# One decoder layer on eight cores: the own products' transfers and queues in another order, halo scales from a table, the mixers' 256 steps from one written order

## What was changed

In the projection stage:

- the sums of squares of the halo rows are no longer made: four transfers of 512 KB (`load_rows`, two in the last of the eight chunks and two behind it), their four squares on ScalarE and two root computations on GpSimd go; the halo tiles are among the sixteen prefix tiles, so their scales are picked out of `rstd` by a 0/1 table (`halo_pick`, a product and a reduction on VectorE);
- SyncE issues weight blocks `NKEY + 3` and `NKEY + 4` ahead of the tables, `NKEY + 5` ahead of the window weights and without the wait for own squares, and `NKEY + 7` ahead of the second part of the compressed keys' data; masks and block rows load one chunk later;
- the queries' squares, sums and power (`q_sq`, `q_ssq`, `q_rstd`) come earlier on ScalarE, VectorE and GpSimd; GpSimd splits `NKEY + 6` behind the queries' power and `NKEY + 7` straight after it; VectorE normalises queries before it splits `NKEY + 7`; the swish comes behind one more of the convolution's fills.

In the mixers, the merged list of steps is replaced by a string of 256 letters (`ORDER`), each of which takes the next step of one of 28 streams. The steps themselves stay the same.

```diff
--- before.py
+++ after.py
@@ -69,6 +69,11 @@
 def own_rows(core):
     return np.concatenate([np.arange(t * P, (t + 1) * P) for t in own_tiles(core)])
+def halo_tiles(core):
+    return [max(t - HALO_TILES + n, 0) for t in own_tiles(core) for n in range(HALO_TILES)]
...
@@ -203,6 +208,9 @@
...
         KH = OWN_TILES * GROUPS
+        PICKS = 2 * HALO_TILES
+        at = BANK // 2
+        halo_pick = spare[:, at:at + PICKS * 2 * NC].rearrange("p (h t) -> p h t", h=PICKS)
         k_raw = m.sb("k_raw", [P, KH, HEAD])
...
@@ -407,17 +416,21 @@
...
             sp.dma_start(kept.conv_flag[:, :], a["conv_flag"]).then_inc(consts_in, 16)
+            sp.dma_start(spare[:, at:at + PICKS * 2 * NC], a["halo_pick"][0].partition_broadcast(P))\
...
-            sp.dma_start(raw_masks, a["masks"]).then_inc(masks_in, 16)
             for n in range(NC):
                 load_x(n + 1)
-                load_rows(2 * n + 2)
-                load_rows(2 * n + 3)
+                if n < NC - 1:
+                    load_rows(2 * n + 2)
+                    load_rows(2 * n + 3)
+                if n == 1:
+                    sp.dma_start(raw_masks, a["masks"]).then_inc(masks_in, 16)
...
@@ -426,9 +439,8 @@
             store_kv(NC - 1)
             load_w(NKEY + 1)
             load_x(NC + 1)
-            load_rows(2 * NC + 2)
-            load_rows(2 * NC + 3)
+            load_w(NKEY + 3)
+            load_w(NKEY + 4)
             for i in range(OWN_TILES):
...
@@ -437,21 +449,19 @@
...
             sp.dma_start(kept.row_decay[:, :], a["row_decay"]).then_inc(tables_in, 16)
             sp.dma_start(kept.q_gains[:, :], a["nsa_q_norm"][0].partition_broadcast(P)).then_inc(tables_in, 16)
+            load_w(NKEY + 5)
             windows.load_weights(sp, a)
-            load_w(NKEY + 3)
-            load_w(NKEY + 4)
             for b in range(2):
                 sp.wait_ge(kv_stored[b], 16 * NC // 2)
             sp.wait_ge(x_lo_done, 2 * NX)
-            sp.wait_ge(squared, 2 * NX)
+            sp.wait_ge(squared, 2 * NC)
             sp.wait_ge(state_used, PREFIX_TILES)
-            load_w(NKEY + 5)
             windows.load_kv(sp, a, kv_scratch, 0)
             load_w(NKEY + 6)
+            load_w(NKEY + 7)
             windows.load_kv(sp, a, kv_scratch, 1)
-            load_w(NKEY + 7)
             sp.wait_ge(tables_in, 16 * (2 * OWN_TILES + 2))
...
@@ -515,27 +525,28 @@
             link(nc.gpsimd.memset(kept.ka_s[MAX_ROW:MAX_ROW + 1, :, :].bitcast(F32), 1.0))
             link(nc.gpsimd.memset(kept.ka_w[MAX_ROW:MAX_ROW + 1, :, :].bitcast(F32), 1.0))
             for n in range(NC):
-                root(n + 1)
-                if n == OWN_STEP:
+                if n < OWN_STEP:
+                    root(n + 1)
+                else:
                     w_low(NKEY)
                 key_root(n, KH)
                 for t in range(2 * n, min(2 * n + 2, PREFIX_TILES)):
                     rotate(t)
             w_low(NKEY + 1)
             w_low(NKEY + 2)
-            root(NC + 1)
             w_low(NKEY + 3)
             w_low(NKEY + 4)
+            w_low(NKEY + 5)
             key_root(NC, WH)
-            w_low(NKEY + 5)
-            w_low(NKEY + 6)
             pool.wait_ge(q_summed_up, 1)
             link(nc.gpsimd.tensor_scalar(q_mean[:, :], q_ssq[:, :], 1.0 / HEAD, EPS, ALU.mult, ALU.add))
             nc.gpsimd.tensor_tensor(q_rstd[:, :], q_mean[:, :], neg_half[:, :], ALU.pow).then_inc(q_powered, 1)
+            w_low(NKEY + 6)
             w_low(NKEY + 7)
             pool.wait_ge(tables_in, 16 * (2 * OWN_TILES + 2))
             pool.wait_ge(own_read["act"], 3)
...
                     key_high(n - 1)
-                square(2 * n + 2)
-                if n == OWN_STEP:
+                if n < OWN_STEP:
+                    square(2 * n + 2)
+                else:
                     w_high(NKEY)
                 if n >= 1:
                     key_copies(n - 1)
                 take_ret(2 * n)
-                square(2 * n + 3)
+                if n < OWN_STEP:
+                    square(2 * n + 3)
                 if n == OWN_STEP:
                     w_high(NKEY + 1)
                 take_ret(2 * n + 1)
@@ -666,17 +679,21 @@
             nc.scalar.copy(third[1][:, :, WB:], gate_lo[:, :, :].bitcast(F32)).then_inc(gates_placed, 1)
             x_high(NC + 1)
             key_copies(OWN_STEP)
-            square(2 * NC + 2)
-            square(2 * NC + 3)
             taken = [f for f in range(len(FILLS)) if FILLS[f][2] == "act"]
             take_own(taken[0])
             w_high(NKEY + 3)
             take_own(taken[1])
+            act.wait_ge(own_read["act"], 2)
+            nc.scalar.activation(q_sq.rearrange("p (t h) d -> p t (h d)", t=OWN_TILES),
+                                 kept.z_own[:, :, Z_NQ:Z_NQ + NSA_HEADS * HEAD], ACT.Square).then_inc(q_squared, 1)
             w_high(NKEY + 4)
             w_high(NKEY + 5)
             act.wait_ge(k_normed, NC + 1)
+            act.wait_ge(q_summed_up, 1)
             nc.scalar.copy(kw_pack[:, :, HEAD:].bitcast(F32R), kw_normed).then_inc(k_high, 1)
             take_own(taken[2])
+            act.wait_ge(tables_in, 16 * (2 * OWN_TILES + 2))
+            nc.scalar.mul(kept.q_gains[:, :], kept.q_gains[:, :], HEAD ** -0.5).then_inc(q_gains_set, 1)
             w_high(NKEY + 6)
             take_own(taken[3])
...
@@ -687,10 +704,6 @@
                           for t in (kept.kb_w, kept.ka_w)]
                 nc.scalar.copy(kb, view)
                 nc.scalar.copy(ka[0:HEAD], view[HEAD:])
-            nc.scalar.activation(q_sq.rearrange("p (t h) d -> p t (h d)", t=OWN_TILES),
-                                 kept.z_own[:, :, Z_NQ:Z_NQ + NSA_HEADS * HEAD], ACT.Square).then_inc(q_squared, 1)
-            act.wait_ge(tables_in, 16 * (2 * OWN_TILES + 2))
-            nc.scalar.mul(kept.q_gains[:, :], kept.q_gains[:, :], HEAD ** -0.5).then_inc(q_gains_set, 1)
             act.wait_ge(own_read["act"], 4)
             nc.scalar.activation(swish_den, kept.z_own[:, :, Z_RG:Z_RG + RW], ACT.Exp, scale=-1.0)\
...
@@ -795,11 +808,20 @@
                 nc.vector.tensor_copy(rstd_bc[:, i * SEG:i * SEG + 2], bc_ps[:, i * 2:i * 2 + 2])                    .then_inc(scales_read, 1)
                 dve.wait_ge(scales_read, i + 1)
+            def scale_halo():
+                dve.wait_ge(rstd_done, NC)
+                link(nc.vector.tensor_tensor(halo_pick[:, :, :], halo_pick[:, :, :],
+                                             rstd[:, 0:2 * NC].unsqueeze(1).to_broadcast([P, PICKS, 2 * NC]),
+                                             ALU.mult))
+                nc.vector.tensor_reduce(rstd[:, 2 * NC:2 * NX], halo_pick[:, :, :], AX_X, ALU.add)\
+                    .then_inc(halo_scaled, 1)
+                dve.wait_ge(halo_scaled, 1)
             def take_window(f):
                 n = FILLS[f][1]
                 dve.wait_ge(own_sum, f + 1)
-                dve.wait_ge(rstd_done, n + 1)
                 for j in range(2):
                     slot = j * WIN_TILES + 2 if n == OWN_STEP else (n - HALO_STEPS[0]) * WIN_TILES + j
                     t = 2 * n + j
...
@@ -852,6 +875,8 @@
             halo_columns(1)
             take_window(1)
             w_low(NKEY + 3)
+            dve.wait_ge(q_squared, 1)
+            nc.vector.tensor_reduce(q_ssq[:, :], q_sq, AX_X, ALU.add).then_inc(q_summed_up, 1)
             w_low(NKEY + 4)
             take_window(4)
             dve.wait_ge(own_read["dve"], 3)
@@ -875,16 +900,6 @@
             convs = [f for f in range(len(FILLS)) if FILLS[f][0] in (5, 6, 7)]
             take_conv(convs[0])
             take_conv(convs[1])
-            dve.wait_ge(q_squared, 1)
-            nc.vector.tensor_reduce(q_ssq[:, :], q_sq, AX_X, ALU.add).then_inc(q_summed_up, 1)
-            w_low(NKEY + 7)
-            take_conv(convs[2])
-            dve.wait_ge(swish_exp, 1)
-            link(nc.vector.tensor_scalar(swish_den, swish_den, 1.0, None, ALU.add))
-            link(nc.vector.reciprocal(swish_den, swish_den))
-            link(nc.vector.tensor_tensor(kept.z_own[:, :, Z_RG:Z_RG + RW], kept.z_own[:, :, Z_RG:Z_RG + RW],
-                                         swish_den, ALU.mult))
-            take_conv(convs[3])
             dve.wait_ge(q_powered, 1)
             dve.wait_ge(q_gains_set, 1)
             for i in range(OWN_TILES):
@@ -893,7 +908,16 @@
                 link(nc.vector.tensor_tensor(q, q, bc(q_rstd[:, heads], HEAD), ALU.mult))
                 link(nc.vector.tensor_tensor(q, q, kept.q_gains[:, :].unsqueeze(1).to_broadcast([P, NSA_HEADS, HEAD]),
                                              ALU.mult))
-                take_conv(convs[4 + i])
+            w_low(NKEY + 7)
+            take_conv(convs[2])
+            take_conv(convs[3])
+            dve.wait_ge(swish_exp, 1)
+            link(nc.vector.tensor_scalar(swish_den, swish_den, 1.0, None, ALU.add))
+            link(nc.vector.reciprocal(swish_den, swish_den))
```

(107 more changed lines are left out.)

1 line of the change is left out of this document (removed).

## The program it belongs to

```python
# x (1, 2048, 1024), 1 layer; all float32
h = rms_norm(x, norm_mix)
z = h @ w_in          # r_q r_k r_v r_g | c_b c_c c_h | n_q n_kc n_vc n_ks n_vs n_kw n_vw n_g
y_ret = retention(r_q, r_k, r_v, r_g)       # 4 heads, xPos rotation, decayed state, group norm, swish gate
y_conv = short_conv(c_b, c_c, c_h, conv_w)  # b * causal width-3 conv of (c * h): needs 2 rows of halo
y_nsa = nsa(...)      # 8 query heads in 2 groups: attention over compressed keys, over the top 8
                      # selected blocks of 64, and over a window of 256; each softmaxed, then gated
x = x + concat([y_ret, y_conv, y_nsa]) @ w_out
h = rms_norm(x, norm_mlp)
x = x + square(relu(h @ w_up)) @ w_down
```

## Baseline

| quantity | value |
|---|---|
| time, median of 3 runs | 695.11 us (694.21 to 696.93) |
| profiled execution's own time | 692.35 us |
| its span, slowest core (core 3) | 690.6 us (all cores 680.3 to 690.6) |
| TensorE matmul busy | 627.9 us (91%) |
| weight load / VectorE / ScalarE / GpSimd busy | 76% / 47% / 37% / 31% |
| mean granted TensorE clock by core | 0.923 to 0.938 of full speed |
| DMA | 81.94 MB, mean 119 GB/s |

### Profiler output for the unedited kernel

The page is one execution under the profiler, slowest core; times in us unless marked ns, Lnnn a source line. Parts: engine busy times, 40 slices in busy tenths (PEclk is TensorE's granted clock), DMA queues, the critical chain, the costliest instruction groups (busy, mean ns, idle before and its releaser), DMA issues. The chain is left out here.

```text
span 690.6 us, 9229 instructions; the slowest of 8 cores (680.3 to 690.6 us)
## 1 busy us (share of the span) xinstructions
PE 627.9 (91%) x3697; PEld 526.9 (76%) x3697; DVE 321.2 (47%) x534; ACT 254.3 (37%) x400; POOL 216.1 (31%) x191
## 2 busy tenths in 40 slices
PE   8898999999999969278997689997989999999997
PEld 5796998998998969266765445454888989899996
DVE  4363642543463544432624765716757253434322
ACT  4561352443242533403143123255363343434320
POOL 0653462354145243380210000000125435252531
PEclk9999999999999989767679689999999999999999
DMA  7944404331624379006000000002827555546311
GB/s 206 284 132 144 125 30 153 115 104 73 237 89 147 101 206 238 13 21 240 4 1 0 1 1 0 0 1 67 291 109 264 186 183 183 189 176 200 111 56 62
DMA packets 28412, 81.94 MB, mean 119 GB/s; under 512 B 3730, under 2 KB 10898, under 8 KB 26322
## 3 DMA queue, kind: packets, MB, share of 16 engines
q1 hardware_dynamic: 28370, 81.35, 37.2%
HBM read 78.20 MB, written 3.15 MB: 118 GB/s over the span
## 5 line engine op out<-in xcount | busy, mean ns | idle before, releaser
L2166 POOL TENSOR_TENSOR out_down_lo<-lasting_down_raw,out_down_hi 128x2048 fp32r<-128x2048 f32 x17 | 79.0, 4649 | 246.9 <-ACT out_down_hi L2216 246.9
L2342 PE MATMUL out_up<-out_x2T_hi,out_up_hi 128*128 128x256 f32 x256 | 72.4, 283 | 1.9 <-DVE out_x2T_lo L2285 1.9
L2342 PE MATMUL out_up<-out_x2T_hi,out_up_lo 128*128 128x256 f32 x256 | 72.4, 283 | 0.0
L2342 PE MATMUL out_up<-out_x2T_lo,out_up_hi 128*128 128x256 f32 x256 | 72.4, 283 | 0.0
L912 PE MATMUL proj_ks<-proj_w_head_hi,proj_xT_hi 128*128 128x256 f32 x192 | 56.0, 292 | 8.4 <-issue 5.2
L713 DVE SCALAR_TENSOR_TENSOR proj_xT_lo<-proj_x_raw,proj_gain,proj_xT_hi 128x256 fp32r<-128x256 f32 x80 | 48.2, 670 | 26.2 <-ACT proj_xT_hi L570 26.2
L912 PE MATMUL proj_ks<-proj_w_head_lo,proj_xT_hi 128*128 128x256 f32 x192 | 55.7, 290 | 0.0
L912 PE MATMUL proj_ks<-proj_w_head_hi,proj_xT_lo 128*128 128x256 f32 x192 | 55.6, 289 | 0.0
L2216 ACT CAST out_down_hi<-lasting_down_raw 128x2048 fp32r<-128x2048 f32 x20 | 38.1, 1906 | 44.5 <-PE out_acc L2324 38.2
L912 PE MATMUL proj_ret<-kept_w_tail_hi,proj_xT_hi 128*128 128x512 f32 x128 | 51.5, 402 | 0.0
L2342 PEld LDWEIGHTS out_up<-out_x2T_hi,out_up_hi 128*128 128x128 f32 x256 | 49.1, 192 | 2.6 <-issue 2.1
(11 more groups left out here) (386 smaller groups left out, 1549.8 us busy)
## 6 DMA issues: line engine op xcount, KB each, us to landing
lasting_up_raw<-in_w_up_blocks SPq DMA_DIRECT2D x16, 1024.0 KB, 5.1
lasting_down_raw<-in_w_down SPq DMA_DIRECT2D x16, 1024.0 KB, 4.9
proj_x_raw<-in_x_chunks SPq DMA_DIRECT2D x20, 512.0 KB, 7.0
proj_x_nat<-in_x_rows SPq DMA_DIRECT2D x20, 512.0 KB, 4.6
proj_w_raw<-in_w_blocks SPq DMA_DIRECT2D x12, 512.0 KB, 7.7
proj_w_late<-in_w_blocks SPq DMA_DIRECT2D x8, 512.0 KB, 11.3
lasting_down_raw<-in_w_out SPq DMA_DIRECT2D x4, 1024.0 KB, 6.3
kept_w_early<-in_w_blocks SPq DMA_DIRECT2D x4, 512.0 KB, 12.7
```

What stands on the lines that cost most here:

```text
L2166: return sub(dn_lo[:, d % 2, :, :], dn_raw[:, d % 2, :, :], dn_hi[:, d % 2, :, :].bitcast(F32), ALU.subtract)
L2342: mm = nc.tensor.matmul(up_ps[n % 2][:, j * T:(j + 1) * T], w[:, n % 2, k, cols], h[:, k, :], start=k == 0 and i == 0, stop=k == KT - 1 an ...
```

## A guess before measuring

The prediction took TensorE to be bound by late weights in the last own products and by short dependent chains in the mixers, with the output stage TensorE-bound and unchanged: 695.1 - 19 - 5 = 671 us, range 658 to 684.

## On the chip

Run time went down by 8.5%.

The changed kernel takes 638.67 us in the median of its four executions against 696.02 us for the kernel before: the ratio is 0.9153, 95% interval 0.9090 to 0.9216, so about 57 us less.

The account below looks back on a forecast made before the run.

Parts of the forecast that it names:

- the direction: Whole kernel: faster by over 0.5% with chance 0.94, within 0.03, slower 0.03.
- the queues: Projection stage: SyncE's row transfers and GpSimd's late split cause the late weights; the change lets weights go some 14 us earlier.
- the mixers' term: Mixers: the new order of steps was to take 5 us off.
- The own products wait for late weights, 19 us of waiting go, the clock gives 2 us and new waits take 2: End of projection stage: nearly all of the 6.3 and 12.7 us waits removed; 19 + 2 - 2 = 19 us less.
- Another order fills a quarter of the mixers' idle time of 19.4 us, 5 us: Mixers: short dependent chains set TensorE's waits; another order can fill perhaps a quarter of 19.4 us, 5 us less.
- Little clock is gained in the mixers: Mixers, mean clock 0.84: filling waits brings little clock, with no time put down for it beyond the 5 us.
- the short dependent chains: Mixers: selection and row maxima set TensorE's waits; perhaps a quarter of these can be filled, 5 us.
- With less waiting the clock rises at the end of the projection stage: Last own products, mean clock 0.81: TensorE idles less, so less runs below full clock; 2 us put down.
- The other side, an order that makes the small engines release late,: Mixers: ScalarE or VectorE release scores late, keeping the clock low; must lose over 24 us, ending about 700 us; slower: chance 0.03.

## Looking back

### Why the prediction was wrong: the direction and the queues were right, the mixers' term was far too small

The forecast was 671 us (658 to 684), 24 us less than before: 19 us from the projection stage and 5 us from the mixers. 638.67 us was measured, ratio 0.9153 (0.9090 to 0.9216), with 19.2 us from the projection stage and 37.8 us from the mixers.

**The main cause of the measured outcome is the new order of the mixers' steps.** With that order alone, on the untouched projection stage, the kernel took 658.26 us, ratio 0.9453 (0.9382 to 0.9524), and its mixers 137.5 us instead of 173.8 us. With the transfers, queues and halo scales alone it took 673.81 us, ratio 0.9686 (0.9621 to 0.9752), all of it in the projection stage. The product of the two ratios, 0.9156, is that of the whole: within the intervals, the halves do not help or hinder each other.

Step by step:

- *The own products wait for late weights, 19 us of waiting go, the clock gives 2 us and new waits take 2: the mechanism is right, and that the sum fits so closely is partly luck.* The stage ended 19.2 us sooner in the mean of the cores (297.8 to 278.6 us), and between 238 us and the barrier TensorE's idle time fell by 15.6 us (19.2 to 3.6) and its busy time by 3.5 us (40.6 to 37.0) at a higher clock. But the sum had been read from core 3 alone, and that core's stage ended 27.0 us sooner; over the cores it was 10.7 to 27.0 us. On core 3 the waits of 12.7 and 6.3 us before the last blocks became 1.6 us and nothing, and the split of the last block on GpSimd moved from 291.0 to 262.7 us. The rotations behind that split still end the stage, as was said, and 3.4 of the 4.5 us of waiting behind the barrier remain.
- *Another order fills a quarter of the mixers' idle time of 19.4 us, 5 us: the step that failed (5 us forecast, 37.8 us measured for the stage).* The whole mixers stage has 21.2 us of idle TensorE in the mean of the cores; the new order leaves 5.3 us. Three quarters went, 15.9 us. The prediction took the short dependent chains to be nearly a floor. For the longest of these waits it is shown that it was a matter of what stood in the list beside it: in the old order the choice of blocks had one window maximum and one output step behind it and then a transposition that waited 5.6 us for VectorE (core 3); in the new one eight steps of window attention stand in between, and the wait is gone. With those eight steps put ahead of the choice, and nothing else changed, a wait of 3.4 us was back on all eight cores and the mixers took 143.4 instead of 136.0 us, 3.2 us of it idle time and 4.2 us busy time for the same products.
- *Little clock is gained in the mixers: failed as well, and by more (nothing was put down for it, 21.9 us measured).* TensorE's busy time in the mixers, for the same products, went from 152.6 to 130.7 us, 21.9 us less, at a mean granted clock of 0.816 before and 0.946 after. Busy time multiplied by clock is 124.5 before and 123.6 after, so the work in full-clock time hardly changed. Thus 37.8 us are 15.9 us of waits and 21.9 us of clock. That clock hangs on waits is shown for three of them: with the new projection stage and the old order, idle products (products whose result is overwritten) put into waits of 5.6, 2.7 and 2.1 us shortened the mixers from 174.1 to 167.4 us although 47 products were added and no wait was taken away; in the 30 us from the selection on the mean granted clock was 0.89 to 0.94 where it had been 0.73 to 0.74. The stage's own products took 11.0 us less there, which is half of the 21.9 us; for the other half the link to the waits is argued and not shown.
- *With less waiting the clock rises at the end of the projection stage: right, and it stays inside that stage.* There it went from 0.84 to 1.00 on core 3 (from 240 us to the barrier). The mixers had nothing of it: with the old order they took 174.1 us behind the dense end and 173.8 us behind the old one.
- *The other side, an order that makes the small engines release late,* did not come: VectorE's work of 84 to 85 us fits into a stage of 136 us as it did into one of 172 us (core 3). The price put on it was also off: to end slower than before, the mixers would have had to lose only the 19 us that the queues give, not 24.

Where in the order the gain sits: with the first 60 of the new order's 256 steps the mixers took 155.4 us, with 135 steps 143.7 us, with all 136.0 us, against 174.1 us with the old order. Half comes from the front, where retention and compression alternate, and of those 18.7 us only 4.5 us are idle time and 14.2 us busy time, at a mean clock of 0.89 instead of 0.81. Of the last 7.7 us, from the 121 steps behind, 4.3 us are idle time and 3.4 us busy time at an unchanged clock.

The Trainium skill, TensorE: Matmul & The Clock Gate, section HAM oscillation, tells of such a mechanism in a kernel that waits for transfers: a wait between groups of products lets the clock fall to half, and the next group starts cold. The trace agrees for a wait on VectorE: in the kernel before, core 3's clock fell to 0.50 at 380.1 us, in the middle of the 5.6 us wait for the selection (377.9 to 383.5 us), and stayed there for another 10.3 us behind it. The same section of the Trainium skill prices a throttled stretch at half its length. An estimate by that section of the Trainium skill from the mean clocks here, (1 - 0.816) x 173.8 - (1 - 0.946) x 136.0 = 24.6 us, stands beside the measured 21.9 us of busy time; the estimate must come out higher, since low-clock time in which TensorE is idle is in it and costs no busy time.

What stays open: why the clock in the old order's first 60 us stayed low where TensorE was busy nearly all the time. In the kernel before it fell on core 3 about 1 us behind the 2.7 us wait at 318.3 us and then stayed at 0.50 for 17 us:

```profile
322.15:339.15 17.00, 16.78 (x68) 13.09 (x69) 10.16 (x26) 2.95 (x6) 2.90 (x5) 0.50 0.36 150
```

The 2.7 us wait is part of it: over the first 60 us of the mixers the mean clock of the eight cores is 0.70 with the old order behind the new projection stage, 0.80 with idle products in that wait, and 0.88 with the new order's first 60 steps. Whether the rest is less idle time or other products next to each other was not tried. Nor is it shown when a wait costs the clock: behind the same 3.4 us wait it fell to 0.50 on core 3 and stayed at 1.00 on core 0. The queues' 19.2 us were not split by a run into fewer transfers, earlier issue and GpSimd's order; on core 3 the last weights were issued 19.4 us sooner (248.8 instead of 268.2 us), and their split on GpSimd came 13.9 instead of 22.8 us behind the issue, which speaks for a part of both.

### What to carry to other kernels

Price a wait of TensorE in a stage of many short waits at its length and the clock it can cost: here the clock was the larger share, 21.9 of 37.8 us. When a change rewrites the order of a whole stage, take the stage's full idle time (here 21.2 us) and its full clock loss (busy time times one minus the mean clock, an estimate: 152.6 x 0.184 = 28 us) as what is at stake before saying how much of it moves. And look at the work that could stand between a slow engine's step and the product that needs it: here eight independent steps in that place took a wait of 3.4 us away.

### What the runs showed of the hardware

- Two changes in successive stages multiplied to the ratio of the whole (0.9156 and 0.9153, intervals of 0.007 each). The stage behind the barrier took 173.8 us with a 12.7 us wait of TensorE (core 3) shortly ahead of it and 174.1 us without.
- Products added into waits, 47 of 128x512 bf16, made the stage 6.7 us shorter (174.1 to 167.4 us in the mean of the cores).
- TensorE busy does not mean full clock: in the kernel before core 3 was granted 0.50 for 17 us (322.15 to 339.15) in which it was busy for 16.8.
- The same wait of 3.4 us had the clock fall to 0.50 behind it on core 3 and left it at 1.00 on core 0.
- In the output stage all eight cores were granted 0.99 to 1.00 from 490 to 620 us with TensorE busy 128 to 130 of 130 us, in the kernel before and in the changed one.
